# Attention heads in pairs, a separate place for the short down block, and weight splits ahead of the norms, in a two-block transformer kernel

## What was changed

The short third block of the second half of the down products gets its own tiles `w3_hi` and `w3_lo`; the alternation of the two other places then turns by one (`turn`). At the norms behind the feed-forwards (`L % 3 != 1`) the two next blocks are split ahead, the first before the norm begins. The product order before these norms takes block 1 of tile 3 in two parts, and the two tiles of a pair are turned bank by bank. The weight split among the bias tiles moves from behind all eight heads to behind four. In the attention the combinations go through two heads together: both scores, then both value products with their matmuls alternating between the heads. The scale and the sign go into `q`, `bias` and masks, so that one VectorE operation adds the bias and takes the minimum, in place of three; exp gets `scale=-1`.

```diff
+        w3_hi = sb("w3_hi", [P, 2, BC], F32R, on=two)
+        w3_lo = sb("w3_lo", [P, 2, BC], F32R, on=two)
...
-C_H_STEPS = range(1, 33)
+C_H_STEPS = (1, 0, 3, 2, 1, 0, 1, 0)
...
+            def turn_normed(L, pair):
+                pe.wait_ge(S["ln_z"], 4 * L + 2 * pair + 2)
+                for bank in range(4):
+                    if pair:
+                        pe.wait_ge(S["v_done"], 8 * L + bank + 1)
+                    for c in (2 * bank, 2 * bank + 1):
+                        for i in range(2):
+                            last = nc.tensor.transpose(A[:, bank, (c % 2) * 256 + i * P:(c % 2) * 256 + i * P + P],
+                                                       x[:, 2 * pair + i, c * P:c * P + P], I)
+                    last.then_inc(S["tp"], 1)
...
+                    s = (Pos.off + Pos.turn + b) % 2
+                    wh, wl = (w3_hi, w3_lo) if third and b == 2 else (w_hi[:, s], w_lo[:, s])
...
-            FF_ORDER = ((0, 0), (0, 1), (0, 2), (0, 3), (1, 0), (2, 0), (1, 1), (2, 1), (1, 2), (1, 3), (2, 2), (2, 3))
+            FF_ORDER = ((0, 0, 0, 4), (0, 1, 0, 4), (0, 2, 0, 4), (0, 3, 0, 4), (1, 0, 0, 4), (2, 0, 0, 2), (1, 1, 0, 4),
+                        (2, 1, 0, 2), (1, 2, 0, 4), (1, 3, 0, 2), (1, 3, 2, 4), (2, 2, 0, 2), (2, 3, 0, 2))
...
-                combos = [(h, j) for h in range(NA_H) for j in range(4)]
+                combos = [(h, j) for g in range(0, NA_H, 2) for j in range(4) for h in (g, g + 1)]
...
-                    if i >= 2:
-                        pe.wait_ge(S["n_m"], so_far(l, "n_m") + i - 1)
+                    if i >= 2 and i % 2 == 0:
+                        pe.wait_ge(S["n_m"], so_far(l, "n_m") + i)
...
-                    pe.wait_ge(S["n_tc"], so_far(l, "n_tc") + i + 1)
+                    pe.wait_ge(S["n_tc"], so_far(l, "n_tc") + i + 2)
...
                     for k in range(a, b):
-                        last = mm(A[r:r + 64, 3, j * P:j * P + P], vp[:, k, h * 64:h * 64 + 64],
-                                  pt_slot(i)[:, (k - a) * P:(k - a + 1) * P],
-                                  start=(k == a), stop=(k == b - 1), skip_group_check=True)
-                    last.then_inc(S["n_o"], 1)
+                        for e in range(2):
+                            last = mm(A[64 * e:64 * e + 64, 3, j * P:j * P + P], vp[:, k, (h + e) * 64:(h + e) * 64 + 64],
+                                      pt_slot(i + e)[:, (k - a) * P:(k - a + 1) * P],
+                                      start=(k == a), stop=(k == b - 1), skip_group_check=True)
+                    last.then_inc(S["n_o"], 2)
 
                 for i in range(len(combos) + 3):
+                    if i < len(combos) and i % 2 == 0:
+                        scores(i)
+                        scores(i + 1)
                     if i < len(combos):
-                        scores(i)
-                    if i in C_H_STEPS:
-                        advance(c_h, 1)
+                        advance(c_h, C_H_STEPS[i % 8])
                     if 2 <= i < len(combos) + 2:
                         turn(i - 2)
-                    if i >= 3:
+                    if i >= 3 and i % 2:
                         pv(i - 3)
...
             def layer_norm(L):                       # ScalarE
 
+                inner, ahead = L < 3 * DEPTH - 1, L % 3 != 1
+                if inner and ahead:
+                    split(ahead=1)
                 normed(L, 0)
                 normed(L, 1)
-                if L < 3 * DEPTH - 1:
-                    split()
-                    normed_operand(L, 0)
-                    split()
+                if inner:
+                    if not ahead:
+                        split()
+                    normed_operand(L, 0, (0, 1))
+                    if ahead:
+                        split(ahead=1)
+                    normed_operand(L, 0, (2, 3))
+                    if not ahead:
+                        split()
...
                 for h in range(NA_H):                # VectorE, bias tiles
+                    if h == 4:
+                        split()
+                        Pos.u, Pos.end = Pos.u + 1, Pos.end + 2
                     for m, off in enumerate((16, 0, 16, 32, 16)):
...
-                split()
-                Pos.u, Pos.end = Pos.u + 1, Pos.end + 2
...
-                    link(stt(out=w.rearrange("p (b n) -> p b n", n=P),
-                             in0=A[:, i % 2, 0:n].rearrange("p (b n) -> p b n", n=P), scalar=NA_D ** -0.5, in1=b,
-                             op0=ALU.mult, op1=ALU.add))
-                    link(nc.vector.tensor_reduce(nmx[:, 2, i:i + 1], w, AX.X, ALU.max))
-                    ts(nmx[:, 0, i:i + 1], nmx[:, 2, i:i + 1], -1.0, None, ALU.mult).then_inc(S["n_m"], 1)
+                    nc.vector.tensor_tensor_reduce(
+                        out=w.rearrange("p (b n) -> p b n", n=P), in0=A[:, i % 2, 0:n].rearrange("p (b n) -> p b n", n=P),
+                        in1=b, scale=1.0, scalar=3e38, op0=ALU.add, op1=ALU.min,
+                        accum_out=nmx[:, 0, i:i + 1]).then_inc(S["n_m"], 1)
```

More of the change, by code:

```diff
@@ L92, in mask @@
         lo = np.clip(c - 8, 0, GRID_W - 16)
-        return np.where((k >= lo) & (k < lo + 16), 0, NEG)
+        return np.where((k >= lo) & (k < lo + 16), 0, -NEG)
     masks = np.stack([mask(0, 0), mask(2, 1), mask(1, 1), mask(1, 2), mask(3, 3)], 1)
@@ L97, in constants @@
     for k in range(NA_R):
-        sel[k - i % NA_R + 7, k, i] = 1.0
+        sel[k - i % NA_R + 7, k, i] = -1.0
     pool = np.zeros((P, 4, 4, 144))
@@ L300, in _ @@
                 pair, off, ubase, u = 0, 0, 0, 0
+                turn = 0
             def gemm_steps(kbs, jobs, operand_ready=None, fine=False):
@@ L306, in gemm_steps @@
                 for b, nk in enumerate(kbs):
-                    s = Pos.off % 2
+                    s = (Pos.off + Pos.turn) % 2
                     pe.wait_ge(lo_done, 2 * Pos.pair + Pos.off + 3)
@@ L430, in gemm_token_halves @@
                     for b in range(2):
-                        s = (Pos.off + b) % 2
+                        s = (Pos.off + Pos.turn + b) % 2
                         if p == 0:
@@ L447, in gemm_token_halves, with gemm_last_half @@
                             if p == 0 and b and n == 1:
-                                turn_normed(L, 2)
-                                turn_normed(L, 3)
+                                turn_normed(L, 1)
                 Pos.off += 2
                 Pos.u += 1
-            def gemm_last_half(kbs, order, hi, lo, between):
+            def gemm_last_half(kbs, order, hi, lo, between, third=False):
                 first, last_of = {}, {}
-                for i, (b, t) in enumerate(order):
+                for i, (b, t, k0, k1) in enumerate(order):
                     first.setdefault(b, i)
@@ L466, in gemm_last_half @@
                         pe.wait_ge(g_free[t], Pos.ubase + Pos.u + 1)
-                    for k in range(kbs[b]):
-                        last = emits[t](at[b] + k, w_hi[:, s, k, :], w_lo[:, s, k, :], b == 0 and k == 0,
+                    for k in range(k0, k1):
+                        last = emits[t](at[b] + k, wh[:, k, :], wl[:, k, :], b == 0 and k == 0,
                                         b == len(kbs) - 1 and k == kbs[b] - 1)
@@ L471, in gemm_last_half @@
                         last.then_inc(blk_used, 1)
-                    elif b == len(kbs) - 1:
+                    elif b == len(kbs) - 1 and k1 == kbs[b]:
                         last.then_inc(g_done[t], 1)
@@ L476, in gemm_last_half @@
                 Pos.u += 1
-            FF_ORDER = ((0, 0), (0, 1), (0, 2), (0, 3), (1, 0), (2, 0), (1, 1), (2, 1), (1, 2), (1, 3), (2, 2), (2, 3))
-            OUT_ORDER = ((0, 0), (0, 1), (1, 0), (1, 1), (0, 2), (0, 3), (1, 2), (1, 3))
+                if third:
+                    Pos.turn = 1 - Pos.turn
+            FF_ORDER = ((0, 0, 0, 4), (0, 1, 0, 4), (0, 2, 0, 4), (0, 3, 0, 4), (1, 0, 0, 4), (2, 0, 0, 2), (1, 1, 0, 4),
+                        (2, 1, 0, 2), (1, 2, 0, 4), (1, 3, 0, 2), (1, 3, 2, 4), (2, 2, 0, 2), (2, 3, 0, 2))
+            OUT_ORDER = ((0, 0, 0, 4), (0, 1, 0, 4), (1, 0, 0, 4), (1, 1, 0, 4), (0, 2, 0, 4), (0, 3, 0, 4), (1, 2, 0, 4),
+                         (1, 3, 0, 4))
             def transposes(src, tiles, groups):
@@ L752, in between @@
                                 bias(1)
[L753 to L759, removed]
+                            if L < 3 * DEPTH - 1 and i == 8:
+                                pe.wait_ge(S["ln_c"], 1)
+                                if L % 3 == 0:
+                                    pe.wait_ge(S["b_gc"], so_far(l, "b_gc") + NA_R)
+                            if L < 3 * DEPTH - 1 and i == 9:
+                                turn_normed(L, 0)
+                        gemm_last_half(downs, FF_ORDER, h_hi, h_lo, between, True)
                     N.ff += 2 * units
@@ L819, in pv @@
                     h, j = combos[i]
-                    r = 64 * (h % 2)
```

(46 more changed lines are left out.)

## The program it belongs to

```python
for l in range(2):
    x = layer_norm(ALPHA * x + 0.5 * swiglu(x, ffn1_w_gate[l], ffn1_w_up[l], ffn1_w_down[l]), ln_g[l, 0], ln_b[l, 0])
    proj = x @ w_in[l]                       # x: 512 tokens x 1024
    u, gb, gc, h, q, k, v = jnp.split(proj, splits, axis=-1)
    y_a = pool_mixer(u, pool_w[l], pool_scale[l])
    y_b = gated_conv_mixer(gb, gc, h, conv_w[l])
    y_c = neighbourhood_attention(q, k, v, rpb[l])   # 8 heads of 64, softmax over a window, with a bias
    y = jnp.concatenate([y_a, y_b, y_c], axis=-1) @ w_out[l]
    x = layer_norm(ALPHA * x + y, ln_g[l, 1], ln_b[l, 1])
    x = layer_norm(ALPHA * x + 0.5 * swiglu(x, ffn2_w_gate[l], ffn2_w_up[l], ffn2_w_down[l]), ln_g[l, 2], ln_b[l, 2])
```

## Baseline

| | |
|---|---|
| time, median of 3 runs | 3273.99 us (3273.09 to 3275.67) |
| profiled execution | 3282.79 us, span 3281.0 us |
| TensorE matmul busy (PE) | 3047.6 us, 93% |
| TensorE weight load busy (PEld) | 2477.9 us, 76% |
| VectorE busy (DVE) | 1434.5 us, 44% |
| ScalarE busy (ACT) | 992.3 us, 30% |
| chain that ended last | PE 84%, DVE 10%, ACT 5%, issue 2% |
| mean granted TensorE clock | 0.967 |

### One profiled run, no edit

How to read it: one execution, slowest core, us unless ns; L and a number is a source line. 1 busy time by engine, 2 the same in 40 slices (tenths; PEclk the granted TensorE clock), 3 DMA queues, 4 the chain that set the end, 5 groups by cost and what they waited for, 6 DMA issues and landing times.

```text
span 3281.0 us, 33414 instructions
## 1 busy us (share of the span) xinstructions
PE 3047.6 (93%) x14369; PEld 2477.9 (76%) x14369; DVE 1434.5 (44%) x1988; ACT 992.3 (30%) x1234; POOL 91.4 (3%) x96
## 2 busy tenths in 40 slices
PE   6999997699999969999989999999999998999998
PEld 5878776577777758888765788887888775688886
DVE  4345247733523673333445543234423354544234
ACT  3322332232232222222433432224213242342122
POOL 0010000100000010000100000000000100000000
PEclk9999999799999979999998999999999998999999
DMA  4222121222121203222420223222222421123222
GB/s 183 76 85 77 52 72 67 71 77 77 53 93 48 78 30 119 100 93 103 88 94 14 77 90 116 90 98 96 103 103 90 104 90 39 52 79 114 91 102 77
DMA packets 40659, 275.84 MB, mean 84 GB/s; under 512 B 5492, under 2 KB 5682, under 8 KB 8768
## 3 DMA queue, kind: packets, MB, share of 16 engines
q1 hardware_dynamic: 35136, 253.77, 22.3%
q0 software_dynamic: 4560, 16.27, 2.2%
q10 hardware_dynamic: 816, 3.67, 0.3%
HBM read 269.50 MB, written 2.10 MB: 83 GB/s over the span
## 4 chain that ended last, share of the span: by engine, by line
PE 84%; DVE 10%; ACT 5%; issue 2%; DMA 0%; ACTq 0%; DVEq 0%; POOLq 0%
PE G L347 14%; PE G L349 14%; PE G L348 14%; PE G L359 11%; PE G L361 11%; PE G L360 11%; DVE w_lo L1255 2%; PE A L805 1%; ACT w_hi L897 1%; PE A L826 1%; PE A L588 1%; ACT xT_f L962 1%; DVE bm L1791 1%; PE A L489 1%; PE A L603 1%
## 5 line engine op out<-in xcount | busy, mean ns | idle before, releaser
L1255 DVE TENSOR_TENSOR w_lo<-raw,w_hi 128x2048 fp32r<-128x2048 f32 (+1 forms) x240 | 541.4, 2257 | 907.7 <-ACT w_hi L897 906.9
L347 PE MATMUL G<-xT_hi,w_hi 128*128 128x512 f32 (+1 forms) x2272 | 872.4, 384 | 39.3 <-DVE w_lo L1255 19.5
L349 PE MATMUL G<-xT_hi,w_lo 128*128 128x512 f32 (+1 forms) x2272 | 858.6, 378 | 0.0
L348 PE MATMUL G<-xT_lo,w_hi 128*128 128x512 f32 (+1 forms) x2272 | 858.5, 378 | 0.0
L897 ACT ACTIVATE w_hi<-raw 128x2048 fp32r<-128x2048 f32 (+1 forms) x240 | 451.4, 1882 | 1004.2 <-PE G L361 555.5
L347 PEld LDWEIGHTS G<-xT_hi,w_hi 128*128 128x128 f32 x2272 | 433.0, 191 | 150.6 <-issue 40.0
L349 PEld LDWEIGHTS G<-xT_hi,w_lo 128*128 128x128 f32 x2272 | 433.4, 191 | 78.8
L348 PEld LDWEIGHTS G<-xT_lo,w_hi 128*128 128x128 f32 x2272 | 433.5, 191 | 73.2
L359 PE MATMUL G<-w_hi,h_hi 128*128 128x512 f32 x704 | 280.0, 398 | 0.0
L361 PE MATMUL G<-w_hi,h_lo 128*128 128x512 f32 x704 | 279.1, 396 | 0.0
L360 PE MATMUL G<-w_lo,h_hi 128*128 128x512 f32 x704 | 279.0, 396 | 0.0
(11 more groups left out here) (268 smaller groups left out, 3118.0 us busy)
## 6 DMA issues: line engine op xcount, KB each, us to landing
raw<-in_stream SPq DMA_DIRECT2D x240, 1024.0 KB, 4.9
lnr<-in_ln_rows POOLq DMA_DIRECT2D x6, 1024.0 KB, 5.4
row<-in_rows POOLq DMA_DIRECT2D x6, 512.0 KB, 8.0
fA<-in_mem POOLq DMA_DIRECT2D x2, 1024.0 KB, 7.6
x<-in_x ACTq DMA_DIRECT2D x1, 2048.0 KB, 10.7
out<-x SPq DMA_DIRECT2D x4, 512.0 KB, 2.6
shift_t<-work POOLq DMA_DIRECT2D x32, 62.0 KB, 11.1
cst<-in_const ACTq DMA_DIRECT2D x1, 1474.0 KB, 13.8
```

The source lines that it names most:

```text
L347: mm(o, a, hi[:, c, at:at + n], start=start and own_start, stop=False, **k)
L348: mm(o, a, lo[:, c, at:at + n], start=False, stop=False, **k)
L349: return mm(o, wl[:, col:col + P], hi[:, c, at:at + n], start=False, stop=stop, **k)
L1255: tt(w_lo[:, s, 0:nk, :], raw[:, s, 0:nk, :], w_hi[:, s, 0:nk, :].bitcast(F32), ALU.subtract).then_inc(lo_done, 1)
```

## A guess before measuring

The prediction took TensorE's own order, more than VectorE, to bind in the attention. Its terms, 22 us for overlapping heads, 4 us for VectorE and 12 us for the norms, made 38 us: 3274 to 3236 us, between 3206 and 3262.

## Measured

Change in run time: -2.2%.

The changed kernel takes 3203.84 us (median, 3201.53 to 3205.53) against 3273.54 us: a ratio of 0.9784, 95% interval 0.9772 to 0.9797, or 69.7 us.

The account below looks back on a forecast made before the run.

Parts of the forecast that it names:

- The sum of 38 us: Whole kernel: 22 us for overlapping heads, 4 us for VectorE's step, 12 us for the norms; 3274 to 3236 us.
- 22 us for two heads that overlap on TensorE: Attention: neighbours on different row or column halves overlap, 0.7 us a pair, 16 pairs in each of 2 layers.
- 4 us for a shorter step of VectorE in the attention: Attention: one operation of about 0.56 us replaces bias, maximum and negation, only shortening the wait behind each score; 4 us.
- 12 us for the norms: Norms: splits ahead remove waits for split weights, 19.3 us in seven places, some turning into operand waits; 12 us.
- one of two score records of a pair overlap: Attention scores: second head's first record runs beside first head's last, 0.42 us a pair at three blocks, about 0.35 mean.
- half of what the products could give: Attention value products: half would be 0.80 us of 1.60, but records also load weights; 0.35 us taken.
- its case for a slower kernel: Attention: halves do not overlap, pairs lock step, 0.6 us new idle a pair, lower clock; about 3290 us, slower 0.05.
- the headline: Attention: two heads of a pair side by side overlapping on TensorE, forecast at 22 us.

## Afterwards

### Why the time fell by 70 us where 38 were forecast

**The main cause.** No single part carries the result: the attention, the norms and the pool mixer all became shorter, and the granted clock rose in all three. The sum of 38 us had 22 us for two heads that overlap on TensorE, 4 us for a shorter step of VectorE in the attention, and 12 us for the norms. In the two traces, whose spans differ by 79.6 us, the attentions are 34.6 us shorter, the norms with the products that follow them 27.2 us (20.2 + 7.0), and the two pool mixers 16.8 us. At the norms and the pool mixers TensorE lost waits and the low clock behind them. In the attention its idle time grew, in the first from 5.4 to 19.8 us; there its busy time fell, and the stage became shorter through the overlap or VectorE's single operation, either of which brings most of it, and the higher clock that came with them; with neither of the two and the rest of the change left in, the attentions took 99.2 and 98.2 us, as long as before (96.6 and 100.6 us). Single parts undone in the changed kernel cost, by the medians: the weight splits ahead of the norms 30.6 us, the attention's overlap together with VectorE's single operation 32.9 us (5.0 and then 27.8), the residual's place 18.6 us. That is 82 us against 69.7 us for the whole; by the ratios to the kernel before it is 29.5, 29.5 and 14.4 us, 73 us against 71, so within the noise the parts add up. In the 30.6 us are 12 us of the attentions, which that edit does not touch. The forecast of 3236 us (3206 to 3262) was too high by 32 us; its direction was right, the terms for the norms and for the attention as a whole were too small, and one term was missing.

**The missing step: the residual.** The sum put nothing for the residual of the last two tiles, which VectorE now works behind the second projection instead of behind the third; the line belongs to the change, though the description and the diff above do not show it. In the kernel before ScalarE waited 7.15 us for it ahead of the pool mixer's copies, TensorE 6.5 us behind them in each layer, and the pool product then ran at 1061 ns where it takes 592 ns after the change, with the granted clock at 0.74 and 0.77 in the stage (1.00 after). TensorE's wait, from its waits in the kernel before (1300 us to the end; us in total, times, longest), and ScalarE's, from the timeline:

```profile
PE A L787 <- ACT lnr L1184: 13.0, 2, 6.5
...
1716.38 1.08 ACT L1184 ACTIVATE lnr<-A 128x512 f32<-128x512 f32 x2 [7.15 <-DVE x L1713]
```

The row of 13.0 us stood second in the list of TensorE's waits, right behind the largest one for split weights (13.1 us), which the forecast used. With that line alone put into the kernel before, the ratio was 0.9941 (0.9924 to 0.9958), 20 us by the medians; with it alone undone in the changed kernel, the time rose by 18.6 us.

**The norms, 12 us forecast.** The step was that 19.3 us of waits for split weights stand in seven places and that some of it turns into other waits. The waits did go: none for `w_lo` is left. Some did turn: the two of 3.1 us at the norms behind the mixers, ahead of which nothing is split, became waits of 2.3 us for VectorE's `x`. The term was too small all the same, for two reasons that the traces show. At each of the three norms that got the splits ahead a wait of 2.3 us that the profile puts to issue stands 8 us in front of the one for `w_lo`, and the sum left it out:

```profile
1604.67 0.35 PE L359 MATMUL G<-w_hi,xT_hi 128*128 128x256 f32 x1 [2.30 <-issue]
...
1615.53 0.41 PE L359 MATMUL G<-w_hi,xT_hi 128*128 128x256 f32 x1 [3.10 <-DVE w_lo L1255]
```

It ended when VectorE had made the second low part of the turned tiles (at 1604.57), and these parts stood behind a weight split of 2.29 us on VectorE. And at two of the three norms stretches at the low clock came behind both waits: of the 10.1 us that norm and projections of a layer became shorter, 6.4 are idle time and 3.7 busy time, with the granted clock up from 0.98 to 1.00. Measured are 27.2 us in the norm stages, of which 18.1 us come back there when the two splits go back to their old places (5.7, 5.7 and 6.7 us at the three norms). The remaining 9 us were not taken apart by a run; the wait for the `w_lo` that VectorE made behind the bias tiles, 1.9 us in each layer, is among them.

**The overlap of two heads, 22 us forecast.** The mechanism was right and its effect on TensorE too small: the forecast let one of two score records of a pair overlap and half of what the products could give. In the trace both overlap in full, four score records in 0.85 us and twelve product records in 0.81 us, and TensorE's busy time in the first attention fell from 91.2 to 62.3 us. Some 20 us of this fall are the overlap: with nothing overlapping and all else as changed TensorE was busy 82.4 us there, at a clock of 1.00; the rest goes with the clock. But the step from there to the time failed. That kernel took 3208.89 us, 5.0 us over the full change by the medians, and the intervals of the two ratios overlap almost fully. Only where VectorE kept its three operations was the overlap worth what was forecast, 21 us (3215.40 against 3236.71 us). The gain was turned into a new wait: the transposes of both tiles of a pair go through one bank, so they and ScalarE's copies take turns, and the value products of the pair wait for the second copy. ScalarE has time to spare, 36.0 of 82.1 us busy; in this trace it is the taking of turns that makes the wait; a second bank was not tried. TensorE now waits 29.3 us in the two attentions for these copies, where its waits before named none of them. ScalarE in the changed kernel, around 1732 us:

```profile
1731.94 0.49 ACT L1230 ACTIVATE work<-A 128x384 f32<-128x384 f32 x1 [1.70 <-PE A L822]
1732.33 0.61 ACT L1222 ACTIVATE work<-work,nmx 128x384 f32<-128x384 f32 x1
1732.84 0.19 ACT L1222 ACTIVATION_READ_ACCUMULATOR work<-work,nmx 128x1 f32 x1
1733.13 0.49 ACT L1230 ACTIVATE work<-A 128x384 f32<-128x384 f32 x1
```

TensorE ends the first transposes at 1731.91, ScalarE copies from 1731.94 to 1732.43, the next transposes begin at 1732.58, their copy runs from 1733.13 to 1733.62, and the products begin at 1733.67: of the 2.25 us from the first transposes (1731.42) TensorE idles 1.25 us (0.67 + 0.58). The Trainium skill, in "TensorEngine Tiling (Array Packing)", section Tiling Modes, says that different tiles of the array can load weights and multiply in parallel; the four records in 0.85 us agree. The same page, in the section Performance Considerations, says that tiling speeds up TensorE but not the evacuation of PSUM, and that after a fourfold speed-up this copy may become the bottleneck. Here two halves at a time were enough for 29.3 us of waits for ScalarE's copies.

**VectorE's single operation, 4 us forecast.** The step was that VectorE is not the limit and a shorter operation only shortens a wait. Put alone into the kernel before, it was indeed worth nothing (ratio 1.0003, 0.9994 to 1.0012). In the changed order, where the scores of a pair wait for both extrema, it is worth 11.6 us with the heads overlapping and 27.8 us with the heads apart. Of the 26.1 us by which the attentions differ in the second case, some 18 go with the clock, which is 0.88 and 0.90 with three operations and 1.00 and 0.96 with one (an estimate, reckoned as in the next paragraph). So a term taken from the old order's waits missed what the new order makes of the same operation: either the overlap (21 us) or the single operation (28 us) brings most of the attention's gain, and the second of the two adds 5 to 12 us. Which part of the new order does it was not tested.

**The clock.** The sum had no gain for it; a lower clock stood only in its case for a slower kernel. At a granted clock of 0.90 and 0.86 the attentions before had about 19 and 28 us at 1.2 GHz (twice the missing share times the stage); after, about 3 and none. If half of such a stretch is lost, that is about 24 us before and 2 after, an estimate from those two columns, and about 22 of the attention's 34.6 us. What drops the clock in the attention is not settled. The pool mixer's gap of 6.5 us ahead of it is not the whole cause: without that gap the attentions of the otherwise unchanged kernel still took 95.1 and 96.6 us at 0.91 and 0.89. Nor is the work in it alone: in the changed kernel with only the weight splits of the norms put back, the first attention took 92.5 us at 0.83 and the second, the same instructions, 82.0 us at 0.98. In the first the clock fell, for 27 us, while TensorE waited 1.90 us for VectorE's `y_lo` in the middle of the stage; the second has the same wait of 1.90 us, and its clock stayed up.

### What to carry to other kernels

Read every row of the limiting engine's waits, also those whose source line is not the subject of the change's title: a moved piece of VectorE's work ended a wait of 6.5 us a layer and was worth 17 to 20 us, not far from the 22 us forecast for the headline. Where an engine is given overlap, ask at once which engine must now keep up; here, with VectorE's step already short, the turns of transposes and ScalarE's copies through one bank took back all but some 5 us of it. And a part that is worth nothing alone, as VectorE's single operation was, can be worth 28 us in the new order, so measure parts both alone and undone.

### What the runs showed of the hardware that was not expected

- Matmuls on different column halves overlapped without alternating in the program: with all records of one head ahead of those of the other, eight records took 0.59 us, where four took 0.58 us when the heads stood in separate steps.
- The same stage with the same instructions and the same waits ran at a granted clock of 0.83 (92.5 us) in one layer and 0.98 (82.0 us) in the other, in one execution of the kernel with the norms' weight splits put back; time at 1.2 GHz can turn up in a stage that was not edited.
- The single vector operation shows as two records, 556 ns for 128 x 384 and 84 ns for reading the extremum, about the cost of the plain add of the same size (558 ns).
